# Memory keys and values as a ninth chunk of the attention stream, and a recurrence scanned chunk by chunk

## The edit

The memory becomes chunk 8 of the stream: it is loaded, normalised and cast in rounds 6 and 7 by the code that does this for the chunks. Its 8 key tiles are projected in slots 1 to 8 of round 7, and the first of the 4 value groups behind them. The casts of `w_kv` go to the place that the resident weights held (`shared` lays two sets of tiles over each other). Groups 1 to 3 of the values stay in the stage behind attention, between the steps of the spatial gating and the norms.

The recurrence is finished per chunk inside `attention`: tanh, exp, square, factor, root and input product. The chunks before the core's own are scanned from zero each; what is kept of one is its last state (`usum`) and the sum of `r` (`rsum`, from which the chunk's whole decay `fade` comes). Own decays and inputs (258 wide) are stored to DRAM and read back, and `mixer` joins the chunks by a scan over 7 values, followed by a scan over the 258 own tokens. GELU of the gates is done as they are copied out of PSUM, attention's result is written to `mix` and not to DRAM, softplus of lambda is computed at the start, the last round of attention loses one slot of delay, and the normalisation before `w_out` moves from `mix_out` into `mixer`.

```diff
@@ ChunkNorm.load
+        src = A["xT"][:, at:at + CH] if c < NC else A["memT"]
@@ own_projections
+        RESIDENTS = [("k", KD // 4, i) for i in range(4)] + [("x", KD // 2, i) for i in range(2)] + [("v", KD // 4, i) for i in range(4)]
-                    nc.scalar.activation(out[:, n % 2, 0:bank.shape[-1]], bank, ACT.Copy).then_inc(copied, 1)
+                    nc.scalar.activation(out[:, n % 2, 0:bank.shape[-1]], bank, ACT.Gelu_apprx_tanh).then_inc(copied, 1)
-                    if n == 0:
-                        pe.wait_ge(W.ready, len(ORDER))
+                    pe.wait_ge(W.ready, resident[p[0]])
@@ attention
-        slots = [(it, s) for it in range(NC) for s in range(SLOTS)] + [(NC, s) for s in range(4)]
+        slots = [(it, s) for it in range(NC) for s in range(SLOTS)] + [(NC, s) for s in range(3)]
+        CONVOLVED = [(c, s) for c in range(NC - 1) for s in (4, 7)] + [(NC - 1, 3), (NC - 1, 4)]
+        DECAYED = [(c + 1, 4) for c in range(NC - 2)] + [(NC - 1, 2), (NC - 1, 8)]
+            if it == NC - 1:
+                return ("m", NC, s - 1)
@@ attention, sync
-                        for t, to in ((r, r_d), (u, u_d)):
-                            sp.dma_start(to[m * P:(m + 1) * P, position(c):position(c) + CH], t[:, m]).then_inc(gates_out[m], 16)
+                    if slots[g] == (NC - 2, 7):
+                        sp.wait_ge(projected, his["x", NC - 1, 1])
+                        for n in range(6):
+                            W.load(sp, A["w_kv"][n])
@@ attention, scalar
+                        nc.scalar.activation(r[:, m, 0:n], bank[:, 0:n], ACT.Sigmoid, bias=column(C, "b_a", m), **total)\
+                            .then_inc(r_set, 1)
+                        nc.scalar.activation(u[:, m, 0:n], gate_bank(c, m)[:, 0:n], ACT.Sigmoid, bias=column(C, "b_x", m))\
+                            .then_inc(gated, 1)
+                        act.wait_ge(r_set, LT * c + m + 1)
+                        nc.scalar.activation(th[:, m, 0:n], r[:, m, 0:n], ACT.Tanh, scale=B["spl"][:, m:m + 1]).then_inc(tanhed, 1)
+                def decaying(c):
+                    n = width(c)
+                    act.wait_ge(tanhed, LT * (c + 1))
+                    for m in range(LT):
+                        nc.scalar.activation(r[:, m, 0:n], r[:, m, 0:n], ACT.Exp, scale=B["neg"][:, m:m + 1]).then_inc(decays, 1)
+                    act.wait_ge(decays, LT * (c + 1))
+                    nc.scalar.activation(sqr[:, :, 0:n], r[:, :, 0:n], ACT.Square).then_inc(squares, 1)
...
+                def rooting(c):
+                    act.wait_ge(prod, c + 1)
+                    nc.scalar.activation(th[:, :, 0:width(c)], th[:, :, 0:width(c)], ACT.Sqrt).then_inc(rooted, 1)
@@ attention, vector
+                    c = decay(g, 0)
+                    if c is not None:
+                        dve.wait_ge(squares, c + 1)
+                        nc.vector.scalar_tensor_tensor(out=th[:, :, 0:width(c)], in0=sqr[:, :, 0:width(c)], scalar=1.0,
+                                                       in1=th[:, :, 0:width(c)], op0=ALU.add, op1=ALU.mult).then_inc(prod, 1)
+                    c = decay(g, 1)
+                    if c:
+                        n = width(c)
+                        dve.wait_ge(fed, c + 1)
+                        for m in range(LT):
+                            nc.vector.tensor_tensor_scan(th[:, m, 0:n], r[:, m, 0:n], u[:, m, 0:n], 0.0, ALU.mult, ALU.add)\
+                                .then_inc(swept, 1)
+                        dve.wait_ge(swept, LT * c)
+                        nc.vector.tensor_copy(B["usum"][:, :, NC - 1 - c:NC - c], th[:, :, n - 1:n]).then_inc(recurred, 1)
@@ attention, tensor
+                def memory_keys(p):
+                    bank, (wh, wl) = take_bank(p), W.unit(pe, P)
+                    pe.wait_ge(h_lo, KD * NC)
+                    for k in range(KD):
+                        last = products(nc, bank[:, 0:MEM], wh[:, k], wl[:, k], hi[:, k], lo[:, k], k == 0, k == KD - 1)
+                    last.then_inc(W.used, 1)
@@ recurrence_and_memory becomes mixer; vector
-                    nc.vector.tensor_tensor_scan(th[:, m], r[:, m], u[:, m], 0.0, ALU.mult, ALU.add).then_inc(scanned, 1)
+                for m in range(LT):
+                    dve.wait_ge(faded, m + 1)
+                    nc.vector.tensor_tensor_scan(before[:, m], fade[:, m], B["usum"][:, m], 0.0, ALU.mult, ALU.add).then_inc(carried, 1)
...
+                    nc.vector.tensor_tensor_scan(h[:, m], a[:, m], b[:, m], 0.0, ALU.mult, ALU.add).then_inc(scanned, 1)
@@ mixer, tensor
-                N.average(pe)
-                for u in range(KU):
-                    keys(u)
-                for c in range(VG):
-                    values(c)
                 NN.average(pe, slice(0, 1))
                 pe.wait_ge(sv_normed, VT)
                 pe.wait_ge(w_set, 1)
+                gating(0)
+                values(1)
+                NN.average(pe, slice(1, 2))
+                gating(1)
+                values(2)
+                pe.wait_ge(NN.rooted, 1)
+                NN.average(pe, slice(2, 3))
+                values(3)
```

More of the change, by code:

```diff
@@ L90, in sb, with shared @@
         return self.ctx.enter_context(self.nc.sbuf_tensor(f"{self.stage}_{name}", shape, dt))
+    def shared(self, name, *views):
+        offset = -(-self.nc.sbuf_base // 32) * 32
+        size = max(at + math.prod(shape[1:]) for _, shape, _, at in views)
+        self.sb(name, [P, size])
+        return {n: self.nc.alloc_sbuf_tensor_at(f"{self.stage}_{name}_{n}", shape, dt, offset=offset + 4 * at)
+                for n, shape, dt, at in views}
     def sem(self, name):
@@ L97, with __init__ @@
 class Weights:
[L104 to L108, removed]
+    def __init__(self, nc, S, raw, whi, wlo):
+        self.nc, self.RAW, self.SLOTS, self.raw, self.whi, self.wlo = nc, len(raw), len(whi), raw, whi, wlo
         self.raw_in = [S.sem(f"w_raw_in{s}") for s in range(self.RAW)]
@@ L332, in part_products @@
 def part_products(nc, B, what, tile, bank, hi, lo, k):
+    wh, wl = B[what + "w"]
     if what == "v":
[L335 to L339, removed]
+        t = slice(tile * P, (tile + 1) * P)
+        return products(nc, bank, hi[:, k, t], lo[:, k, t], wh[:, k], wl[:, k], k == 0, k == KD - 1)
+    w = slice(tile * P, (tile + 1) * P)
+    return products(nc, bank[:, 0:hi.shape[-1]], wh[:, k, w], wl[:, k, w], hi[:, k], lo[:, k], k == 0, k == KD - 1)
 def round_keys(nc, B, m, bank):
@@ L401, in _ @@
                     else:
-                        W.load(sp, A["w_res"][n], (B["res_hi"][:, n], B["res_lo"][:, n]))
+                        of, kt, i = RESIDENTS[n]
+                        W.load(sp, A["w_res"][n], tuple(t[:, i * kt:(i + 1) * kt].rearrange("p k n -> p (k n)") for t in B[of + "w"]))
                     if (what, n) == ("u", 4):
@@ L549, in _, with memory_value_products, attention @@
                     last.then_inc(W.used, 1)
-def attention(nc, PS, C, A, B, a_d, r_d, u_d):
+def memory_value_products(nc, pe, W, banks, hi, lo):
+    n = KD // 2
+    for half in range(2):
+        wh, wl = W.unit(pe, 256)
+        for t, bank in enumerate(banks):
+            tok = slice(t * P, (t + 1) * P)
+            for k in range(n):
+                a = half * n + k
+                last = products(nc, bank[:, 0:256], hi[:, a, tok], lo[:, a, tok], wh[:, k], wl[:, k], a == 0, a == KD - 1)
+        last.then_inc(W.used, 1)
+def attention(nc, PS, C, A, B, M, decay_d, input_d):
     SLOTS = 1 + HEADS
@@ L615, in due, with decay, width @@
         def due(g, n):
-            for b in (g - n, g - n - 1):
-                if b >= 0 and has_unit(b) and b + n + (slots[b][0] == NC - 1) == g:
-                    return b
+            b = g - n
+            if b >= 0 and has_unit(b):
+                return b
         def prep(g, slot):
             it, s = slots[g]
-            return it + 2 if s == slot and it + 2 < NC else None
+            return it + 2 if s == slot and it + 2 <= NC else None
+        CONVOLVED = [(c, s) for c in range(NC - 1) for s in (4, 7)] + [(NC - 1, 3), (NC - 1, 4)]
+        DECAYED = [(c + 1, 4) for c in range(NC - 2)] + [(NC - 1, 2), (NC - 1, 8)]
         def recur(g, step):
-            it, s = slots[g - step] if g >= step else (NC, 0)
-            return (it, (4, 7).index(s)) if it < NC and s in (4, 7) else None
+            at = slots[g - step] if g >= step else None
+            return divmod(CONVOLVED.index(at), LT) if at in CONVOLVED else None
+        def decay(g, step):
+            at = slots[g - step] if g >= step else None
+            return DECAYED.index(at) if at in DECAYED else None
+        def width(c):
+            return {0: T, 1: CH - HALO}.get(c, CH)
         def part(g):
@@ L644, in attention @@
             it, s = slots[g]
-            here = [("g",) + recur(g, 2)] if recur(g, 2) else []
-            if prep(g, 5) is not None:
-                here.append(("a", prep(g, 5), 0))
```

(97 more changed lines are left out.)

499 lines of the change are left out of this document (246 added, 253 removed).

## The program it belongs to

```python
def hybrid_mixer(h, ...):
    q, k, v, xr, yg, su, sv = split(h @ w_in)
    a_out = stick_breaking_attention(heads(q), heads(k), heads(v))   # 8 heads of 64, over all earlier tokens
    b_out = rg_lru(causal_dwconv(xr, ...), ...) * gelu(yg)
    c_out = spatial_gating(gelu(su), gelu(sv), ...)                  # rmsnorm(gelu(sv)), then a 128x128 mix
    return (concat([_rms(a_out), _rms(b_out), _rms(c_out)]) * mix_norm) @ w_out

def rg_lru(x, ...):                    # over the whole sequence
    r, i = sigmoid(x @ w_a + b_a), sigmoid(x @ w_x + b_x)
    log_a = -LRU_C * r * softplus(-lam)
    a, u = exp(log_a), sqrt(-expm1(2 * log_a)) * (i * x)
    # h[t] = a[t] * h[t-1] + u[t]

def memory_cross_attention(h, mem_n, w_q, w_kv, w_o):
    k, v = split(mem_n @ w_kv)         # mem_n = rmsnorm(mem): 256 x 1024, w_kv 1024 x 2048
    ...
# block: x += rmsnorm(hybrid_mixer(rmsnorm(x))); x += rmsnorm(memory_cross_attention(...)); x += rmsnorm(conv_gated_ffn(...))
```

## Baseline

| | |
|---|---|
| median of 3 runs | 990.55 us |
| the profiled execution's own time, and its span | 989.64 us, 988.0 us |
| slowest and fastest core in it | 988.0 us, 977.2 us |
| PE busy | 804.5 us (81%) |
| VectorE (DVE) busy | 635.6 us (64%) |
| ScalarE (ACT) busy | 474.1 us (48%) |
| GpSimd (POOL) busy | 215.1 us (22%) |
| moved by DMA | 91.91 MB |
| memory stage, last attention sum (500 us) to first product with `w_out` (628.5 us) | 128 us |

### One profiled run, no edit

How to read it: one execution, slowest core, us unless ns; L and a number is a source line. 1 busy time by engine, 2 the same in 40 slices (tenths; PEclk the granted TensorE clock), 3 DMA queues, 4 the chain that set the end, 5 groups by cost and what they waited for, 6 DMA issues and landing times. The chain is left out here.

```text
span 988.0 us, 17773 instructions; the slowest of 8 cores (977.2 to 988.0 us)
## 1 busy us (share of the span) xinstructions
PE 804.5 (81%) x5677; PEld 741.7 (75%) x5677; DVE 635.6 (64%) x942; ACT 474.1 (48%) x836; POOL 215.1 (22%) x342
## 2 busy tenths in 40 slices
PE   1769699999999999998634877666985799999994
PEld 0769598888888878787523876556885699999994
DVE  3762466777777777764724687665556688887543
ACT  3563354545454545443325952433543466666331
POOL 1012043545454435332421040010001000000001
PEclk9889799999999999999875978786998799999997
DMA  3670111010101011000026650413321355556631
GB/s 112 208 235 22 30 37 36 30 44 23 48 18 53 14 30 36 12 12 12 22 68 205 231 185 28 153 60 120 95 85 44 123 178 184 178 174 208 206 118 43
DMA packets 36537, 91.91 MB, mean 93 GB/s; under 512 B 3952, under 2 KB 19952, under 8 KB 35936
## 3 DMA queue, kind: packets, MB, share of 16 engines
q1 hardware_dynamic: 34896, 83.55, 26.7%
q0 software_dynamic: 1552, 7.23, 2.1%
HBM read 84.07 MB, written 6.69 MB: 92 GB/s over the span
## 5 line engine op out<-in xcount | busy, mean ns | idle before, releaser
L151 PE MATMUL PS<-blk_h_hi,blk_w_hi 128*128 128x258 f32 (+1 forms) x544 | 159.9, 294 | 35.6 <-DVE blk_h_lo L243 32.1
L138 DVE TENSOR_TENSOR blk_w_lo<-blk_w_raw,blk_w_hi 128x1024 fp32r<-128x1024 f32 (+1 forms) x100 | 132.6, 1330 | 61.5 <-ACT blk_w_hi L131 61.5
L152 PE MATMUL PS<-blk_h_lo,blk_w_hi 128*128 128x258 f32 (+1 forms) x544 | 157.5, 289 | 0.0
L153 PE MATMUL PS<-blk_h_hi,blk_w_lo 128*128 128x258 f32 (+1 forms) x544 | 157.3, 289 | 0.0
L151 PEld LDWEIGHTS PS<-blk_h_hi,blk_w_hi 128*128 128x128 f32 x544 | 106.9, 196 | 39.2 <-issue 38.8
L871 DVE TENSOR_TENSOR_SCAN sb_stick<-sb_leave,sb_start 128x514 f32<-128x514 f32 (+1 forms) x71 | 104.0, 1465 | 44.6 <-ACT sb_leave L799 34.6
L131 ACT ACTIVATE blk_w_hi<-blk_w_raw 128x1024 fp32r<-128x1024 f32 (+1 forms) x100 | 109.8, 1100 | 30.1 <-PE PS L153 14.3
L152 PEld LDWEIGHTS PS<-blk_h_lo,blk_w_hi 128*128 128x128 f32 x544 | 107.8, 198 | 0.0
L153 PEld LDWEIGHTS PS<-blk_h_hi,blk_w_lo 128*128 128x128 f32 x544 | 106.8, 196 | 0.0
L151 PE MATMUL PS<-sb_hi,att_res_hi 128*128 128x256 f32 x336 | 95.0, 283 | 0.6 <-DVE att_kk L353 0.6
L153 PE MATMUL PS<-sb_hi,att_res_lo 128*128 128x256 f32 x336 | 93.9, 279 | 0.0
(11 more groups left out here) (299 smaller groups left out, 2237.8 us busy)
## 6 DMA issues: line engine op xcount, KB each, us to landing
blk_w_raw<-w_up SPq DMA_DIRECT2D x44, 512.0 KB, 3.9
blk_w_raw<-w_down SPq DMA_DIRECT2D x16, 704.0 KB, 5.3
blk_w_raw<-w_kv SPq DMA_DIRECT2D x16, 512.0 KB, 5.4
att_x<-xT SPq DMA_DIRECT2D x7, 1024.0 KB, 5.4
blk_w_raw<-w_out SPq DMA_DIRECT2D x8, 512.0 KB, 4.2
blk_w_raw<-w_q SPq DMA_DIRECT2D x8, 512.0 KB, 3.4
blk_w_raw<-w_o SPq DMA_DIRECT2D x8, 512.0 KB, 3.6
own_w_raw<-w_own SPq DMA_DIRECT2D x6, 512.0 KB, 8.2
```

The costliest lines, as they stand in the source:

```text
L138: self.nc.vector.tensor_tensor(lo, self.raw[u % self.RAW][:, 0:n], f32(hi), ALU.subtract).then_inc(self.ready, 1)
L151: nc.tensor.matmul(out, wh, xh, start=start, stop=False)
L152: nc.tensor.matmul(out, wh, xl, start=False, stop=False)
L153: return nc.tensor.matmul(out, wl, xh, start=False, stop=stop)
```

## Measured

New time over old: 1.0285, so slower.

The changed kernel takes 1016.57 us (median of 9 runs) against 990.49 us: a ratio of 1.0285, 95% interval 1.0257 to 1.0313. The ratio is taken from fast runs alone, without the three slow ones among the kernel before's ten (1002.13, 1006.80 and 1015.35 us), and so lies above the quotient of the medians. The forecast was 950 us.

A forecast was written before the change was run, and what follows sets the result against it. From the last attention round to the first output product, PE or a chain that leaves it waiting was taken to bound the kernel. 70 + 8 - 20 - 12 = 46 us off, 6 back: 990.5 - 46 + 6 = 950 us, range 928 to 970.

The forecast's parts named there:

- there is room ... I take 1 us a chunk, 6 us in all: Attention rounds: the recurrence's per-chunk work on ScalarE and VectorE mostly fits beside PE, giving back 6 us in all.
- 20 us more: End of attention: 192 key and 48 value matmuls add 31 us, of which 10.6 us fit into PE's idle time.
- The gain behind attention: Stage behind attention: memory's lead, key stretch and a quarter of the value stretch go, 70 us; 8 more hidden, 12 added.
- 28 + 34 + 8 + 8 off, 12 on: Stage behind attention: lead 28.3, keys 34, value quarter 8, hidden tail 8 us off; new mixer's opening 12 us on.
- The lead to the first value product: New mixer's opening: loads, the gate's norm and the short scan before its first value product, an estimated 12 us.
- the 8 us: Normalisation tail behind attention: values standing between its steps hide an estimated 8 us more.
- The named way to the other side: Gates: sigmoid and tanh in different tables, 41 us of loads on ScalarE, kernel near 985 us; chance within 2% 0.11.
- the 944 us (990.5 less 46): Whole kernel: 70 + 8 - 20 - 12 = 46 us off, before the 6 us given back for per-chunk work.

## Looking back

### Why the prediction was wrong

The forecast was 950 us, 40 us faster; the kernel came out 26 us slower. The main cause is the recurrence's per-chunk work inside the attention rounds. With the decays and scans of chunks 1 to 7 left out, and nothing else changed, the kernel took 984.1 us instead of 1016.6: its ratio to the kernel before fell from 1.0285 to 0.9967.

- **The step that failed is "there is room ... I take 1 us a chunk, 6 us in all".** Rounds 0 to 6 grew by 48.4 us. The forecast took room from busy shares (ScalarE 41.66 and VectorE 54.69 of 75 us). But the engines work in order, and PE's products of one slot (one head's step of a round) wait for the casts and subtractions of the slots just before. A round gets 2.2 us of exp, square and root on ScalarE and one table load of 1.28 us more, and 2.7 us of factor, scans and copy on VectorE. In a round of the changed kernel, ScalarE had cast the next keys at 318.85 us, but VectorE, which had the convolution's taps, the norm's reciprocal, attention's scan and the recurrence's scans and copy to do first, began their subtraction at 323.78 us, and PE waited 4.7 us; without the recurrence's work this wait was 2.2 us. Between 185 and 510 us PE waited 32.1 us for such subtractions, where it had waited 7.0 us. With the norm of the coming chunks in its old slots (the change had moved it, see the next point), a round with this work took 54.6 us and one without 50.0 us (means of rounds 2 to 6). With the same work taken out of slots 4 and 5 and spread over slots 1, 2 and 3, it still took 54.7 us: over the eight cores, the slots gained 1.3 us a round by it, and the stretch at the end of the round lost 1.3 us at a lower clock. So most of the price is that of the work in the stream, and not of the crowded slot that the trace shows at first sight.
- **A second cause the forecast never priced: the chunk norm moved one slot forward.** It put the root and its table load ahead of the keys' cast, PE's average right behind GpSimd's adds (a wait of 1.4 us, each round), and the reciprocal into the slot of the convolution taps. Moved back alone, it took the ratio from 1.0285 to 1.0171, 11 us, though a round then has two table loads more; without the decays the same move adds no load and took the ratio from 0.9967 to 0.9823, 14 us. Round 0, which decays nothing, shows it bare: 61.2 us with the norm early, 54.8 us with it back. In the kernel before it took 50.3 us; what makes the 4.5 us that are left, no run shows.
- **"20 us more" for the end of attention** was 33.1 us, measured from the last round's start to the next stage, and this although the pause between the fold's last copy and the next stage shrank from 6.9 to 1.0 us. Without the decays it is 20.6 us, so here too the recurrence took nearly all that is over: in the last round it sits in slots 2 and 8, and slot 2 fell from 9.4 to 5.2 us without it. ScalarE also waits 7.4 us there for a key weight: the load queue first waits for the last taps, as `own_head` takes the place of the convolution's input. The trace shows this wait; no run took it away.
- **The gain behind attention was right in kind, and 12 us too large.** By the forecast's terms the stage of 115.9 us would have come to some 50 us (28 + 34 + 8 + 8 off, 12 on); it took 61.5 us. The lead to the first value product was 16.2 us instead of 12, and the values did not hide the tail as the 8 us supposed: the last 16 us hold 5.98 us of PE, as the casts of the normalised input, the last values' subtraction and the stage change stand one behind the other.
- **The named way to the other side was the wrong one.** Sigmoid and tanh share a table: tanh starts at 324.66 us, 0.35 us after the sigmoid before it started, with no load between. The loads that did come are one more a round (three more with the norm back in its old slots); in that last kernel, exp and root replaced by tanh took all three away, a round from 54.5 to 53.3 us (rounds 2 to 6, eight cores), and the ratio from 1.0171 to 1.0112, which the intervals don't part. The Trainium skill, in "ScalarE: Activation LUTs", section "What ACT_TABLE_LOAD costs", gives 1283 ns for the load and about 1380 ns for a drain beside it. The load agrees with the trace (1.28 us); of the drain the trace shows nothing in slot 4, where the square starts at 311.43 and lasts 0.64 us, the load starts at 312.08 and the root at 313.38 us.
- **Without these two costs the change is a gain, but not the forecast's.** With the norm back and the decays of chunks 1 to 7 left out, the kernel took 970.4 us, ratio 0.9823. That kernel lacks part of the recurrence, so it is not a version to use, and its gain is not the memory's alone, as the two long scans are gone from the stage behind attention too. It is still 26 us above the 944 us (990.5 less 46) that the forecast had before its 6 us. Over the eight cores rounds 0 to 6 took 357.7 us in it, against 343.7 us in the kernel before; 10 of these 14 us are in rounds 0 and 1, and round 1 still holds the decays of chunk 0. The other 12 us are the stage behind attention, 61.9 us in this kernel too.

Left open: how the price of the per-chunk work splits between ScalarE's instructions and the exchange between the engines. Taking VectorE's and GpSimd's part away was worth 1.2%, taking the rest away as well 2.3% more, and the loads 0.6% with overlapping intervals. In a round of rounds 2 to 6 (eight cores) it is 54.5 us with all of it, 53.3 us without the loads, 52.6 us without VectorE's and GpSimd's part, and 49.8 us without either engine's; the parts need not add up.

### What to carry to other kernels

In a software pipeline with engines that work in order and a distance of one or two slots between producer and consumer, read the room for more work from one slot's timeline (what stands ahead of the instruction that feeds the critical engine), and not from busy shares: here engines busy 55% and 67% of the round had no room for 2 to 3 us of work each. Before moving work from behind a bottleneck stage into it, price it first as if all of it were serial: here that is 2.2 us on ScalarE, a table load of 1.28 us and 2.7 us on VectorE, 6.2 us a round, where leaving the work out of the changed kernel gave 4.0 us a round back (rounds 2 to 6, eight cores) and the forecast had 1 us. Here 48 us in the rounds ate most of the 54 us won behind them. And when a change moves several things in one slot, undo each alone: the crowded slot in the trace named the place, but only the runs gave each cause its share. Read more than the slowest core, too: for the kernel with tanh in place of exp and root it showed rounds of 54.6 us, where six of eight cores had about 53 us.

### What was not expected of the hardware

A long wait of PE can be followed by some of its work at a lower clock. In the changed kernel most of the first 19 products behind the wait of 4.7 us start 0.21 us apart, against 0.12 us in the same place before, and last 0.41 us instead of 0.28: PE's lower level, 1.2 GHz, instead of 2.4; the window there:

```profile
320.50:327.20 6.70, 2.31 (x12) 2.35 (x13) 6.52 (x11) 1.33 (x4) 4.32 (x4) 0.85 0.00 1
```

The Trainium skill, in "TensorE: Matmul & The Clock Gate", Part 1, has the clock gated between 1.2 and 2.4 GHz by how busy PE has recently been, and that agrees with the wider spacing behind the wait.

Waits alone don't tell where the lower clock comes, though. The same 58 matmuls at the end of a round took 11.6 us at a granted clock of 1.00 and 13.3 us at 0.87 in two rounds of one core of the kernel before, with the same two waits of 0.9 and 1.0 us in both:

```profile
307.27:318.85 11.58, 10.32 (x58) 8.51 (x59) 6.96 (x14) 5.53 (x12) 1.30 (x3) 1.00 0.07 14
356.41:369.68 13.27, 12.01 (x58) 9.73 (x59) 6.97 (x15) 5.53 (x12) 1.30 (x3) 0.87 0.08 13
```

What decides between the two, no run shows. It blurs experiments: when exp and root were replaced by tanh to be rid of table loads, the 1.5 us that a round won in two slots was lost again at its end on the slowest core, and kept on six of the other seven.
